# ScalarE's order in the first attention stage: weight copy ahead of or behind the exponentials

**Trace summary.** The page is one execution under the profiler, slowest core; times in us unless marked ns, Lnnn a source line. Parts: engine busy times, 40 slices in busy tenths (PEclk is TensorE's granted clock), DMA queues, the critical chain, the costliest instruction groups (busy, mean ns, idle before and its releaser), DMA issues.

```text
span 794.4 us, 15032 instructions
## 1 busy us (share of the span) xinstructions
PE 786.3 (99%) x5557; PEld 727.2 (92%) x5557; DVE 579.2 (73%) x880; ACT 489.2 (62%) x763; POOL 83.5 (11%) x150
## 2 busy tenths in 40 slices
PE   8999999999999999999999999999999999999997
PEld 7999999998998888889998899999999888888885
DVE  6986897978967877776448665786578787787443
ACT  7779956878666655554346475764756655554434
POOL 9404100058100000000000021000000000000000
PEclk9999999999999999999999999999999999999999
DMA  8724566533546766665665554345555666666651
GB/s 270 223 81 132 165 201 194 185 119 116 169 131 186 215 185 184 204 182 189 188 176 177 178 159 143 122 138 184 163 164 173 187 202 199 186 184 185 188 183 54
DMA packets 101045, 136.31 MB, mean 172 GB/s; under 512 B 5064, under 2 KB 86400, under 8 KB 100992
## 3 DMA queue, kind: packets, MB, share of 16 engines
q1 hardware_dynamic: 99232, 133.23, 55.1%
q0 software_dynamic: 1600, 2.28, 1.0%
q10 hardware_dynamic: 160, 0.07, 0.0%
HBM read 134.51 MB, written 1.05 MB: 171 GB/s over the span
## 4 chain that ended last, share of the span: by engine, by line
PE 96%; DVE 1%; ACT 1%; DMA 1%; issue 0%; SPq 0%; ACTq 0%
PE bank L552 43%; PE bank L621 18%; PE bank L618 10%; PE bank L560 8%; PE bank L665 8%; PE bank L616 3%; PE bank L875 1%; PE bank L857 1%; PE bank L882 1%; DMA stage<-a_w_in 1%; ACT acts L1123 1%; DVE w_lo L1625 1%; PE bank L885 0%; DVE acts L1657 0%; ACT w_hi L1123 0%; PE bank L809 0%
## 5 line engine op out<-in xcount | busy, mean ns | idle before, releaser
L1625 DVE TENSOR_TENSOR w_lo<-stage,w_hi 128x1024 fp32r<-128x1024 f32 x249 | 304.0, 1225 | 138.3 <-ACT w_hi L1123 137.6
L552 PE MATMUL bank<-acts,w_hi 128*128 128x256 f32 (+1 forms) x1936 | 352.1, 284 | 0.3
L1123 ACT ACTIVATE w_hi<-stage 128x1024 fp32r<-128x1024 f32 (+1 forms) x251 | 262.4, 1050 | 122.0 <-PE bank L552 67.9
L552 PEld LDWEIGHTS bank<-acts,w_hi 128*128 128x128 f32 x1936 | 301.4, 192 | 2.6 <-issue 1.7
L552 PE MATMUL bank<-acts,w_lo 128*128 128x256 f32 (+1 forms) x968 | 273.8, 283 | 0.0
L621 PE MATMUL bank<-acts,w_hi 128*128 128x512 f32 x616 | 217.5, 396 | 0.0
L618 PE MATMUL bank<-acts,w_lo 128*128 128x256 f32 x704 | 189.7, 280 | 0.0
L552 PEld LDWEIGHTS bank<-acts,w_lo 128*128 128x128 f32 x968 | 185.6, 192 | 0.0
L621 PEld LDWEIGHTS bank<-acts,w_hi 128*128 128x128 f32 x616 | 115.7, 188 | 25.5
L618 PEld LDWEIGHTS bank<-acts,w_lo 128*128 128x128 f32 x704 | 132.7, 188 | 3.7
L1123 ACT ACTIVATE arena<-bank 128x512 f32<-128x512 f32 (+1 forms) x79 | 43.6, 561 | 66.8 <-PE bank L621 49.0
(11 more groups left out here) (197 smaller groups left out, 677.9 us busy)
## 6 DMA issues: line engine op xcount, KB each, us to landing
stage<-ffn_w_gate SPq DMA_DIRECT2D x44, 512.0 KB, 4.2
stage<-ffn_w_up SPq DMA_DIRECT2D x44, 512.0 KB, 4.1
stage<-ffn_w_down SPq DMA_DIRECT2D x44, 512.0 KB, 3.6
stage<-w_in SPq DMA_DIRECT2D x40, 512.0 KB, 3.6
stage<-a_w_in SPq DMA_DIRECT2D x24, 512.0 KB, 4.6
stage<-b_w_in SPq DMA_DIRECT2D x16, 512.0 KB, 4.2
stage<-a_w_out SPq DMA_DIRECT2D x12, 512.0 KB, 3.5
stage<-b_w_out SPq DMA_DIRECT2D x8, 512.0 KB, 3.6
```

Source lines behind the costliest of these rows:

```text
L552: mm = pe.matmul(dst, w[:, slot, c:c + P], a[:, k, :] if isinstance(k, int) else a[:, bass.ds(k, 1), :], start=start and n == 0, stop=stop ...
L1123: return nc.scalar.activation(out_, in_, func, **kw)
L1625: dve.tensor_tensor(w_lo[:, n % RING, 0:w], src, w_hi[:, n % RING, 0:w].bitcast(F32), ALU.subtract)\
```

**Starting point.**

- time of the profiled execution: 796.24 us
- its span: 794.4 us
- TensorE busy: 786.3 us (99%)
- VectorE busy: 579.2 us (73%)
- ScalarE busy: 489.2 us (62%)
- GpSimd busy: 83.5 us (11%)
- chain that ended last, share of TensorE: 96%
- granted TensorE clock: 1.0
- one round of TensorE from 471 us on: 2.87 us `mix_half` + 0.33 us transposes

**Task.**

```python
def hybrid_mixer(u, positions, w_in, b_gate, w_branch_moba, w_branch_sb, w_out):
    proj = u @ w_in
    q_a, k_a, v_a, q_b, k_b, v_b, g_a, g_b = jnp.split(proj, cuts, axis=-1)
    q_a, k_a = partial_rotary(...), partial_rotary(...)
    y_a = merge_heads(moba_attention(q_a, k_a, v_a))            # 8 heads, softmax
    y_b = merge_heads(stick_breaking_attention(q_b, k_b, v_b))  # 8 heads
    gates = jax.nn.sigmoid(jnp.concatenate([g_a, g_b], axis=-1) + b_gate)
    merged = gate_a * (y_a @ w_branch_moba) + gate_b * (y_b @ w_branch_sb)
    return merged @ w_out
```

**Patch.** In each round ScalarE does the weight copy after the exponentials and the copy of the transposed probabilities, and not ahead of them. The other engines' programs are as before.

```diff
             act.preload_act_table(ACT.Exp)
             for r in range(NH + 5):
-                if r >= 1:
-                    for j in fill(MOBA_FILL, 12, r - 1):
-                        mix_slot(j)
                 if r < NH:
                     softmax_exp(NQ + r, 0)
                 if LAG <= r < NH + LAG:
                     turned(NQ + r - LAG)
+                if r >= 1:
+                    for j in fill(MOBA_FILL, 12, r - 1):
+                        mix_slot(j)
                 if r == LAG + 6:
                     branch_hi(0)
             branch_hi(1)
```

**Predicted.** TensorE's unbroken matmuls, 3.2 us a round, were taken to bound the kernel; ScalarE's late fourth copy would add a 3.25 us wait to 796.26 us, giving 799.5 us, range 798.4 to 800.6.

**After the run.** Change in run time: +0.55%.

The changed kernel takes 800.86 us in the median (799.28 to 801.97, 6 runs) against 796.25 us before (796.21 to 796.82, 6 runs): 1.0055 of the time, 95% interval 1.0042 to 1.0068. It is slower by 4.6 us, and its executions lie in groups: of eight that were recorded in all, two took 799.3 us, five 800.8 to 801.0 us and one 801.97 us. The first profile is of one that took 799.29 us, with a span of 797.5 us.

What follows compares the result with a forecast made beforehand.

Steps and rivals of the forecast that it cites:

- The ring over two engines: ScalarE and VectorE: weight copy, remainder, maximum, hand-over, exponentials wait in a circle, 4.0 us a round, 4.4 to 4.5 from round 4.
- Where the lag lands: TensorE's first value matmuls, at 484.16 us before with 1.1 us of slack, would wait about 3.25 us for the fourth copy.
- the fourth copy of transposed probabilities: On ScalarE after the exponentials of round 7: its end would move from 483.04 to about 487.4 us.
- three rounds of 4.36 us as 4.4: ScalarE's weight copies: two rounds of 4.0 and three of 4.4 us would bring that of round 6 to 482.9 us.
- the first weight copy: On ScalarE, behind the exponentials: its start would move by 0.88 us, from 460.83 to 461.71 us.
- Weights did not run dry first: TensorE's weight supply: the weight ring, three halves ahead, should not be what runs dry first.
- the loss stays: 796.26 + 3.25 = 799.5: After round 7 ScalarE catches up, but TensorE is busy to the end, so the whole 3.25 us wait remains.

**Why the prediction missed.**

The prediction was 799.5 us with a range of 798.4 to 800.6; the median came out at 800.86 us, slower as forecast, but above the range. What caused the 4.6 us: TensorE waited 3.0 us for a copy that ScalarE made too late, and behind that wait its granted clock fell to half, which cost most executions another 1.6 us.

**The ring over two engines, as forecast.** With the exponentials ahead of the weight copy, each round is a chain over ScalarE and VectorE that closes on itself: weight copy, the remainder of that weight half on VectorE, VectorE's row maximum, exponentials, weight copy again. The forecast was 4.0 us a round and 4.4 with the copy of transposed probabilities; the trace has 3.99 and 4.36 us, against TensorE's 3.2. With the changed order of ScalarE kept and only VectorE's maxima taken one round earlier, which opens the ring, the kernel took 796.25 us (before: 796.29). With the copy alone ahead of the weight copy, and the exponentials behind it, it took 796.29 us. So the loss needs the exponentials waiting for a maximum that stands behind the weight remainder; the copy costs nothing by itself, but within the ring it makes a round 0.37 us longer.

**Where the lag lands, as forecast: TensorE's first value matmuls.** They were to wait about 3.25 us for the fourth copy of transposed probabilities, which was to end at 487.4 us. It ended at 487.13, and the values started 3.02 us later than before (487.18 against 484.16 us). Of the 0.2 us too many about 0.12 come from taking three rounds of 4.36 us as 4.4, and 0.08 from the first weight copy, which started that much earlier than forecast. Weights did not run dry first: among the waits of TensorE's weight loads only this one for the copy is new. Nothing was given back up to the end: the span grew by 3.1 us.

**The step that failed: "the loss stays: 796.26 + 3.25 = 799.5".** The sum took the wait as the whole loss. It put at nothing, without a reason, what the wait does to TensorE's clock and so to the work behind it. In the kernel before, TensorE is busy 99% of the span and its granted clock is 1.0 wherever it works. The changed kernel made one idle stretch of 3.0 us, and in a profiled execution of 800.96 us the granted clock behind it was 0.50 (the lower of the two levels, 1.2 of 2.4 GHz) from about 487.5 to 490.9 us, and the value matmuls and the first projection half took 6.17 us. In another execution of the same kernel, of 799.29 us, the clock stayed at 1.00 behind the same wait, and they took 4.58 us. Six of eight recorded executions took over 800.8 us, so the median holds this loss; over the whole execution the five of 800.8 to 801.0 us list a mean granted clock of 0.997, the two of 799.3 us one of 0.999. So 3.0 us of wait and 1.6 us of clock are the 4.6 us measured. When the idle stretch was filled with 24 matmuls that nobody needs, the values were as late as in the changed kernel (487.11 us), but the clock behind it read 1.00 in the profile and all five executions took 799.23 to 799.45 us. That is inside the predicted range, and it is what the prediction had really costed.

The Trainium skill, page "TensorE: Matmul & The Clock Gate", section "HAM oscillation — how this bites in real kernels", describes the same kind of loss: TensorE idles while it waits for a DMA, for some 3 to 5 us in the page's case, falls back to half rate, and starts the next work at that rate. The trace agrees with its 0.50; a wait of 3.0 us was enough for it in one profiled execution and not in the other. The same page says under "What's actually happening" that the window in which activity is watched runs free of the kernel, so that the moment at which the clock changes varies. The two executions with 1.00 and 0.50 behind the same wait fit that, but no run here shows that this is why they differ.

Three things stay open. One execution of the changed kernel took 801.97 us, 1.0 us above the nearest other; it was not profiled. Its mean granted clock is 0.994, below the 0.997 of those five, which points to more time at the lower clock; where that lay is not shown. Whether a shorter wait, say of 1 us, would have kept the clock was not tried. Nor was a third order, with the exponentials ahead of the weight copy and the copy of transposed probabilities behind it.

**What to carry to other kernels.**

Before an in-order engine's work is reordered, follow each moved step's input back through the other engine's program order: if the input stands there behind something that needs the step now placed later, two pipelines become one ring, and its period is the sum of the steps (4.36 us here), to be held against the period of the engine that bounds (3.2 us). If the order is wanted, take the producer one round ahead; that alone brought back all of it here. And when a change makes an otherwise busy TensorE wait, add a second term to the sum: here a wait of 3.0 us cost 1.6 us more in clock, in most executions but not in all, which shows as a widened spread (799.3 to 802 us) before any trace is opened.

**What the runs showed of the hardware.**

A single idle stretch of 3.0 us, after some 480 us of nearly unbroken matmuls, was enough to halve TensorE's granted clock in one profiled execution (0.71, 0.50, 0.50 and 0.53 in the stretches from 487.2 to 491 us, 1.00 from 491 us). The clock fell only at about 487.5 us, when TensorE had been at work again for 0.3 us, and not within the idle stretch. The same stretch left it at 1.00 in another execution. Matmuls without a use, put into the gap, cost nothing here (the values started at 487.11 us with them and at 487.18 without), and the median fell by 1.6 us.

The granted clock of a profile did not show every slow stretch. In the execution of 798.05 us, of the changed order with the maxima a round earlier, the 16 small matmuls from 5.4 us on took 3.67 us without a gap, against 1.99 us in the kernel before, and the granted clock reads 1.00 for both. Why they were slow stays open.
